# A hybrid decoder layer on 8 cores: first half of the u projection in three sweeps, half of the S5 input tables behind the second half of the normalised tokens

## The chip, the cores and the metric

The kernel runs on the 8 cores of one Trainium2 chip, each with the same program on its own window of the sequence. There is no exchange between the cores. The metric is the time on the device of the slowest core, in microseconds.

## What is computed

One layer (DEPTH 1, 512 tokens, width 1024). The part that the change touches is the start of the token mixing:

```python
shift, scale, gate = adaln(c, mix_mod_w[l], mix_mod_b[l])
h = rmsnorm(x, mix_pre_g[l]) * (1.0 + scale) + shift
proj = h @ w_in                       # a slab of 512 columns each: u, k, v, q, ...
# S5: bb = f * b (complex), bu = bb . u, x_t = a * x_(t-1) + bu_t, y = c . x
bb_re = f_re[..., None] * br - f_im[..., None] * bi
bb_im = f_re[..., None] * bi + f_im[..., None] * br
bu_re = jnp.einsum('gnp,btgp->btgn', bb_re, ug)
bu_im = jnp.einsum('gnp,btgp->btgn', bb_im, ug)
```

Beside S5 there are a sparse attention with a token indexer, a gated linear attention, and behind them a feed-forward layer with a causal convolution. All of it is in float32.

## The kernel before

The layout. A core keeps its window of 512 tokens with the features on the partitions: `hT`, `h_hi` and `h_lo` have NK = 8 blocks k of 128 features by 512 tokens. A large projection is computed from two-part numbers: `h_hi` and `h_lo` are a rounded high part and the rest, and so are the weights (`high_at`, `low_at`). Three products make one (`PARTS`): high weights by high h, low weights by high h, high weights by low h. Weights come as panels of 1 MB, half a slab each (four blocks k). SyncE issues their loads in a fixed order (`LOAD_ORDER`), each one once its slot in SBUF is free. ScalarE makes the high half of a panel (`top`, L633), VectorE or GpSimd the low half (`low_part`, L486).

The order. Every engine has its own queue, written out by hand, and semaphores bind them. There is no planner. At the start of the layer:

- TensorE (one helper, L1478, records nearly all products) transposes x into `hT`, multiplies c by the weights of the modulation (`mod_rows_of(j)`, 16 products of 32 columns by 512 each, j = 0 to 3) and turns each result into columns (`mod_columns(j)`, L1607). j = 0 and 1 serve the first four blocks k of h, j = 2 and 3 the last four. The latter stand inside the first half of the u slab: `channel_slab("u", (0,), in_u, h_split)` at L1667 goes over the four output blocks a, within each over k, and within that over the three products; behind a = 0 and a = 1 come `mod_rows_of(2)` and `(3)`, behind a = 2 the columns. Then come the products of iq and of ik, lr and iw, the second half of u, iqT, the lag products, which wait for `s5_tables`, rows of another modulation, transposes of lag and of the tables (w1), and the k slab. The lag transposes wait for VectorE's low part of ik3, the k slab for `panel_split`, the low half of its first panel. Behind the k slab the state products wait for `ub_in`, the u tokens that went through DRAM.
- ScalarE computes `h_hi` from `hT` (L718, signal `h_top`) once `mod_ready` says that the columns of this half are on `mod` and `pre`.
- VectorE prepares the S5 powers `apw` (apr, api) and `bb`, then `w1_table(0)`, then for each half: it sums the columns of the modulation (L1092 to L1100, `mod_ready`), computes `hT` and `h_lo` block by block (L1106, L1108, `h_whole` and `h_split`). Between the halves stand `w1_table(1)` to `(7)` and the signal `s5_tables`. One table is six operations of 128x256 elements (`cmul`, L980 to L986). Behind the second half come the low half of the second u panel, small operations on the phases (L1117 to L1145), the low part of ik3 (L1132), phase doublings (`ph_double`), the low parts of iqT (L1154) and the low halves of the two k panels.
- GpSimd computes eight steps of output tables (L568 to L574, six operations of 128x256 each). Steps 0 and 1 come early. Step 2 waits for `h_split` to reach 8. Ahead of step 5 it waits for `s5_tables` and copies the own tokens (`h_own`, L561, signal `h_kept`). Behind step 7 it stores u to DRAM (L581) and loads it back by eight transfers (L586, `ub_in`).

Of the kernel before, what the change touches and what calls it, by code (L numbers as in the profile page):

```python
# [16 lines left out]
P = 128  # L17
# [9 lines left out]
BW = 512  # L27
NB = BW // P
# [3 lines left out]
L = P // SP_  # L32
# [40 lines left out]
PAN = count_up(PANELS)  # L73
# [48 lines left out]
def high_slot(p):  # L122
# [4 lines left out]
               for i, p in enumerate(SPLIT)}  # L127
# [3 lines left out]
PARTS = ((0, 0), (1, 0), (0, 1))  # L131
# [7 lines left out]
ACC = count_up([("x", NK), ("u", NB), ("iqT", 2), ("k", NB),  # L139
                ("v", NT), ("q", 1), ("qT", 1), ("gk", 2), ("gq", 1), ("gqT", 1),  # L140
                ("gv", NT), ("gr", 1), ("gl0", 1), ("kt", 2), ("gl1", 1), ("gatt", 2), ("gl2", 1), ("kv", 4),
# [47 lines left out]
def build_program(nc):  # L189
# [19 lines left out]
    with ctx:  # L209
# [24 lines left out]
        h_hi, h_lo = tiles(hi_late_r, NK), tiles(lo_late_r, NK)  # L234
# [145 lines left out]
        def acc(n):  # L380
            return bank[n % 4]
# [71 lines left out]
        def panel_parts(p, width):  # L453

            return [v.rearrange("p (k n) -> p k n", n=width) for v in (high_at(p), low_at(p))]
# [4 lines left out]
        def panel_split(eng, p):  # L460

            if p in LOW_BY_POOL:
                eng.wait_ge(low_pool, LOW_BY_POOL.index(p) + 1)
            else:
                eng.wait_ge(low_dve, LOW_BY_DVE.index(p) + 1)
# [509 lines left out]
        def _(dve):  # L975
            st = Steps(dve, vstep)
# [11 lines left out]
            def lows(first, n):  # L988
                for p in range(first, first + n):
                    low_part(dve, p, low_dve)  # L990
# [86 lines left out]
            def w1_table(i):  # L1077
                t = [r_tmp[:, 1024 * (i % 2) + 256 * n:1024 * (i % 2) + 256 * n + 256].rearrange(
                    "p (g q) -> p g q", g=GP) for n in range(4)]
                a = [p[:, :, L - 1 - i:L - i].broadcast_to([P, GP, SP_]) for p in (apr, api)]  # L1080
                cmul(w1T[:, 0, :, i, :], w1T[:, 1, :, i, :], *a, bb[:, 0], bb[:, 1], t)
# [2 lines left out]
                return v.rearrange("p (s k) -> p s k", s=2)[:, :, 4 * half:4 * half + 4]  # L1084

            acc_read(dve, ACC["x"] + 2 * NT - 1)
            w1_table(0)
            for half in range(2):
                part = slice(4 * half, 4 * half + 4)
                for j in (2 * half, 2 * half + 1):  # L1090
                    dve.wait_ge(mod_cols, j + 1)
                    st.do(dve.tensor_reduce(mod[:, 4 * MOD_SLABS[j]:4 * MOD_SLABS[j] + 4], four_sums(turned_bank(j)),  # L1092
                                            AX.X, ALU.add))
                st.settle()
                st.do(tt_(halves_of(mod[:, :], half), halves_of(mod[:, :], half),
                          halves_of(cols[:, V["mod_b"]:V["mod_b"] + 16], half), ALU.add))
                st.settle()
                if half:
                    dve.sem_inc(slow_out, 1)
                stt(pre[:, part], halves_of(mod[:, :], half)[:, 1], 1.0, cols[:, V["pre"] + 4 * half:V["pre"] + 4 * half + 4],  # L1100
                    ALU.add, ALU.mult).then_inc(mod_ready, 1)
                if half == 0:
                    lows(PAN["u"], 1)
                for k in range(4 * half, 4 * half + 4):
                    dve.wait_ge(h_top, k + 1)
                    ts(hT[:, k], hT[:, k], pre[:, k:k + 1], mod[:, k:k + 1], ALU.mult, ALU.add).then_inc(h_whole, 1)  # L1106
                    dve.wait_ge(h_whole, k + 1)
                    tt_(h_lo[:, k], hT[:, k], h_hi[:, k].bitcast(F32), ALU.subtract).then_inc(h_split, 1)  # L1108
                if half == 0:
                    for i in range(1, L):  # L1110
                        w1_table(i)
                    st.settle()
                    dve.sem_inc(s5_tables, 1)
            lows(PAN["u"] + 1, 1)

            mag, pc, ps = S[17], S[18], S[19]
            st.do(tt_(mag, S[4], S[4], ALU.mult))  # L1117
# [358 lines left out]
        def _(pe):  # L1476
            def mm(dst, w, moving, start, stop, signal=None, **kw):
                ins = pe.matmul(dst, w, moving, start=start, stop=stop, **kw)  # L1478
                if signal is not None:
                    ins.then_inc(signal, 1)  # L1480

            def acc_free(n):
                if n >= 4:
                    acc_copied(pe, n - 4)
# [6 lines left out]

                return panel(first + 2 * k // kt, width)[:, k % (kt // 2)]

            def channel_slab(name, halves=(0, 1), between=None, split=None):

                for half in halves:
                    panel_split(pe, PAN[name] + half)
                    w = panel_parts(PAN[name] + half, BW)
                    for a in range(NB):
                        n = ACC[name] + a  # L1500
                        if half == 0:
                            acc_free(n)
                        for k in range(4):
                            if split and a == 0:
                                pe.wait_ge(split, 4 * half + k + 1)
                            for i, (wp, hp) in enumerate(PARTS):
                                end = half == 1 and k == 3 and i == 2
                                mm(acc(n)[:, :], w[wp][:, k, P * a:P * a + P], (h_hi, h_lo)[hp][:, 4 * half + k],
                                   half == k == i == 0, end, acc_done if end else front_used if half == 0
                                   and a == NB - 1 and k == 3 and i == 2 else None)  # L1510
                        if between:
                            between(half, a)
# [124 lines left out]
            def mod_rows_of(j):  # L1637

                if j >= 2:
                    pe.wait_ge(mod_rows, 2)  # L1640
                    pe.wait_ge(mod_ready, 1)
                for half in range(2):
                    gemv_panel(MOD_PANELS[2 * j + half], mod_bank(j))

            def mod_columns(j):
                pe.wait_ge(mod_rows, j + 1)
                gemv_columns(gemv[:, j % 2], turned_bank(j), mod_cols)
# [9 lines left out]
            for j in range(2):  # L1657
                mod_columns(j)

            def in_u(half, a):  # L1660
                if a < 2:
                    mod_rows_of(2 + a)
                elif a == 2:
                    for j in range(2, 4):
                        mod_columns(j)

            channel_slab("u", (0,), in_u, h_split)  # L1667
            panel_here(pe, PAN["iq"])
            pe.wait_ge(small_here, 32)
            for half in range(2):  # L1670
# [8 lines left out]
                for k in part:  # L1679
                    mm(side(SIDE["lrik"])[0:LRW, :], small[:, k], hT[:, k], k == 0, k == NK - 1,  # L1680
                       side_done if k == NK - 1 else None)
            channel_slab("u", (1,), None, h_split)
            side_copied(pe, SIDE["iq"])
            pe.wait_ge(iq_half, 1)
            for i in range(2):
# [399 lines left out]
```

## Time and profile before

| | |
|---|---|
| median of 3 runs | 475.1 us (474.82 to 475.14) |
| profiled execution | 476.69 us |
| its span, slowest core (core 2) | 474.8 us |
| spans of the 8 cores | 458.9 to 474.8 us |
| TensorE busy | 411.3 us, 87% |
| VectorE busy | 243.8 us, 51% |
| ScalarE busy | 172.2 us, 36% |
| GpSimd busy | 106.6 us, 22% |
| moved by DMA | 108.80 MB, 229 GB/s in the mean |

A row of a timeline gives the start from the span's beginning, the duration, the engine and the line of the kernel, what it writes and reads, how many instructions are merged, and in brackets how long the engine had been idle and what ended that. Matmuls overlap: one may be shown with 0.39 us while the next starts 0.23 us later. The granted clock of TensorE is given as a share of 2.4 GHz, so 0.50 is 1.2 GHz.

### The profile page before, as it was taken

What the parts mean: (1) busy time and instruction counts of PE and PEld (TensorE: products, weight loads), DVE (VectorE), ACT (ScalarE), POOL (GpSimd) and SP (SyncE); (2) the same over time, 40 slices, a digit from 0 to 9 for tenths busy, and PEclk for the clock granted to TensorE, in tenths of its full rate; (3) what the DMA queues carried; (4) which work ended last, traced back from release to release, by engine and by line L of the source; (5) the groups of instructions that cost most, each with busy time, mean ns of one, the idle gap of its engine ahead of it and who ended that gap; (6) DMA issues with size and microseconds to landing.
All of it is one profiled execution on the core that took longest, in us unless ns stands there. A gap on an engine that the chain in (4) does not pass through costs nothing.

```text
span 474.8 us, 5777 instructions; the slowest of 8 cores (458.9 to 474.8 us)
## 1 busy us (share of the span) xinstructions
PE 411.3 (87%) x2204; PEld 231.7 (49%) x2204; DVE 243.8 (51%) x571; ACT 172.2 (36%) x257; POOL 106.6 (22%) x115
## 2 busy tenths in 40 slices
PE   0646989999689987999898999999869599999994
PEld 0514658666466736766433454557547223223431
DVE  2599999994399958110320140137793402444631
ACT  4722154504440213542345435477715311101210
POOL 2580059925100003330500000022734000000000
PEclk9977999999889998999988999999988799999998
DMA  7999523659912464423699997555697999999600
GB/s 216 326 322 322 173 97 135 220 155 241 251 63 90 179 231 211 169 97 127 214 329 328 342 342 281 190 187 186 189 338 253 336 331 351 341 347 358 280 0 22
DMA packets 16715, 108.80 MB, mean 229 GB/s; under 512 B 2128, under 2 KB 2272, under 8 KB 4400
## 3 DMA queue, kind: packets, MB, share of 16 engines
q1 hardware_dynamic: 14560, 103.03, 63.5%
q0 software_dynamic: 1536, 4.48, 3.6%
q10 hardware_dynamic: 592, 0.94, 0.8%
q8 instruction: 17, 0.28, 0.2%
q14 instruction: 10, 0.08, 0.1%
HBM read 106.60 MB, written 1.57 MB: 228 GB/s over the span
## 4 chain that ended last, share of the span: by engine, by line
PE 57%; DMA 12%; DVE 4%; POOL 4%; issue 3%; ACT 1%; SPq 1%; ACTq 0%; DVEq 0%; POOLq 0%
PE bank L1478 54%; DMA h_lo<-panels 5%; DMA u_dram<-r_u 2%; DMA r_u<-u_dram 2%; DMA ring<-panels 2%; PE bank L1593 1%; PE bank L1983 1%; DVE ring_r L486 1%; POOL r_u L586 1%; POOL r_kv L568 1%; POOL r_kv L569 1%; PE bank L1897 1%; SPq L503 1%; DVE r_tmp L1372 1%; POOL r L573 0%
## 5 line engine op out<-in xcount | busy, mean ns | idle before, releaser
L1478 PE MATMUL bank<-ring,r_s 128*128 128x512 f32 x80 | 37.8, 623 | 4.1 <-DMA ring<-panels 3.6
L486 POOL TENSOR_TENSOR ring_r<-ring,highs_r 128x2048 fp32r<-128x2048 f32 x4 | 18.3, 4580 | 98.7 <-ACT highs_r L633 98.7
L1478 PE MATMUL bank<-h_hi_r,highs_r 128*128 128x512 f32 x80 | 34.1, 426 | 7.0 <-DVE h_lo_r L1108 5.8
L1478 PE MATMUL bank<-ring,r 128*64 128x512 f32 (+3 forms) x136 | 37.9, 553 | 0.0
L1439 DVE TENSOR_SCALAR r_s<-bank,cols_sb 128x64 f32<-128x64 f32 x44 | 12.1, 337 | 44.0 <-PE bank L1478 43.9
L1478 PE MATMUL bank<-h_lo_r,highs_r 128*128 128x512 f32 x80 | 32.5, 406 | 0.0
L633 ACT ACTIVATE highs_r<-ring 128x2048 fp32r<-128x2048 f32 x13 | 24.8, 1907 | 20.7 <-DMA ring<-panels 13.2
L1478 PE MATMUL bank<-h_hi_r,ring_r 128*128 128x512 f32 x80 | 32.3, 403 | 0.0
L1478 PE MATMUL bank<-highs_r,h_hi_r 128*128 128x512 f32 (+1 forms) x72 | 28.6, 398 | 0.0
L1593 PE MATMUL bank<-ident,r 128*128 128x128 f32 x44 | 8.9, 385 | 22.0 <-DVE r L1034 16.5
L1478 PEld LDWEIGHTS bank<-ring,r_s 128*128 128x128 f32 x80 | 15.2, 197 | 25.6 <-issue 19.0
L1478 PE MATMUL bank<-highs_r,h_lo_r 128*128 128x512 f32 (+1 forms) x72 | 27.3, 379 | 0.0
L1478 PE MATMUL bank<-ring_r,h_hi_r 128*128 128x512 f32 (+1 forms) x72 | 27.3, 379 | 0.0
L1478 PE MATMUL bank<-highs,r 128*64 128x512 f32 (+1 forms) x80 | 26.9, 602 | 0.0
L1478 PE MATMUL bank<-ring,cpad 128*32 128x512 f32 x160 | 21.6, 623 | 5.1 <-DMA ring<-panels 5.1
L1333 DVE CUSTOM_DVE_ANT_0 r_tmp<-bank,mb 128x512 f32<-128x512 f32 x8 | 5.5, 690 | 38.0 <-PE bank L1478 38.0
L633 ACT ACTIVATE r<-bank 128x512 f32<-128x512 f32 (+1 forms) x26 | 14.3, 601 | 29.1 <-PE bank L1478 29.0
L486 DVE TENSOR_TENSOR ring_r<-ring,highs_r 128x2048 fp32r<-128x2048 f32 x9 | 21.0, 2346 | 7.3 <-ACT highs_r L633 7.2
L1478 PEld LDWEIGHTS bank<-h_hi_r,highs_r 128*128 128x128 f32 x80 | 15.8, 197 | 15.4 <-issue 10.7
L633 ACT ACTIVATE gemv<-bank 128x512 f32<-128x512 f32 x12 | 7.2, 597 | 43.5 <-PE bank L1478 37.4
L1478 PE MATMUL bank<-h_hi,r 128*64 128x512 f32 (+1 forms) x80 | 22.7, 649 | 0.0
L1478 PE MATMUL bank<-h_lo,r 128*64 128x512 f32 (+1 forms) x80 | 21.0, 602 | 0.0
(401 smaller groups left out, 872.9 us busy)
## 6 DMA issues: line engine op xcount, KB each, us to landing
ring<-panels SPq DMA_DIRECT2D x58, 1024.0 KB, 9.2
h_hi<-panels SPq DMA_DIRECT2D x12, 1024.0 KB, 9.9
h_lo<-panels SPq DMA_DIRECT2D x12, 1024.0 KB, 9.4
r<-panels SPq DMA_DIRECT2D x6, 1024.0 KB, 11.4
highs<-panels SPq DMA_DIRECT2D x6, 1024.0 KB, 9.0
r<-x SPq DMA_DIRECT2D x4, 512.0 KB, 9.4
r_kv<-panels SPq DMA_DIRECT2D x2, 1024.0 KB, 13.9
u_dram<-r_u POOLq DMA_DIRECT2D x1, 1024.0 KB, 11.7
```

What stands on the lines that cost most here:

```text
L486: eng.tensor_tensor(low_at(p), panel_at(p), high_at(p).bitcast(F32), ALU.subtract).then_inc(signal, 1)
L503: sp.dma_start(panel_at(p), panels[p]).then_inc(panel_in[slot(p)], 16)
L568: st.do(pool.tensor_tensor(t[0], cT[:, 0], ar, ALU.mult))
L569: st.do(pool.tensor_tensor(t[1], cT[:, 1], ai, ALU.mult))
L586: pool.dma_start(ub[SP_ * j:SP_ * j + SP_, :, :], u_dram[:, :, j, :].rearrange("g p m -> p g m")).then_inc(ub_in, 16)
L633: act.activation(dst, src, ACT.Copy, scale=scale).then_inc(signal, 1)
L1333: dve.tensor_tensor_reduce(logit[:, i % 2], side(n)[:, :], mb, -(DH ** -0.5), 3.0e38, ALU.add, ALU.min, amax[:, i:i + 1]).then_inc(side_ou ...
L1372: tt_(mtmp[:, m], acc(n)[:, :], gate[:, i, m], ALU.mult).then_inc(acc_out[n % 4], 1)
L1439: ts(cb[:, t % 2, r], turned(t)[:, b, s, 2:2 + OWN], col("conv_w", 2 * 2 * NF + ch), col("conv_b", ch), ALU.mult, ALU.add).then_inc(conv_0, 1)
L1478: ins = pe.matmul(dst, w, moving, start=start, stop=stop, **kw)
L1593: ins = pe.transpose(acc(n)[0:size, P * i:P * i + P], src[:, size * i:size * i + size], ident[:, :])
L1897: ins = pe.transpose(side(n)[:, P * j:P * j + P], prob[:, (i - 1) % 2, P * j:P * j + P], ident[:, :])
```

## The change

Three things are edited.

1. TensorE: the first half of the u slab is written out with the kind of product as the outermost loop, then k, then the output block a. All 16 products of high weights by high h come first; they wait for `high_ready` and for `h_top`, not for `h_split`. Then `mod_rows_of(2)`; the 16 products of low weights by high h, ahead of which it waits for `panel_split`; `mod_rows_of(3)`; the 16 products of high weights by low h, with the columns j = 2 and 3 behind the second k. The number of products is the same.
2. VectorE: `w1_table(0)` moves from ahead of the first half to behind it. Between the halves stand tables 0 to 3. Tables 4 to 7 and the signal `s5_tables` stand behind the low half of the second u panel.
3. `channel_slab` has its last two parameters in the other order, and the call for the second half of u is adapted.

```diff
@@ -1084,7 +1084,6 @@
                 return v.rearrange("p (s k) -> p s k", s=2)[:, :, 4 * half:4 * half + 4]
 
             acc_read(dve, ACC["x"] + 2 * NT - 1)
-            w1_table(0)
             for half in range(2):
                 part = slice(4 * half, 4 * half + 4)
                 for j in (2 * half, 2 * half + 1):
@@ -1107,11 +1106,13 @@
                     dve.wait_ge(h_whole, k + 1)
                     tt_(h_lo[:, k], hT[:, k], h_hi[:, k].bitcast(F32), ALU.subtract).then_inc(h_split, 1)
                 if half == 0:
-                    for i in range(1, L):
+                    for i in range(4):
                         w1_table(i)
-                    st.settle()
-                    dve.sem_inc(s5_tables, 1)
             lows(PAN["u"] + 1, 1)
+            for i in range(4, L):
+                w1_table(i)
+            st.settle()
+            dve.sem_inc(s5_tables, 1)
 
             mag, pc, ps = S[17], S[18], S[19]
             st.do(tt_(mag, S[4], S[4], ALU.mult))
@@ -1491,7 +1492,7 @@
 
                 return panel(first + 2 * k // kt, width)[:, k % (kt // 2)]
 
-            def channel_slab(name, halves=(0, 1), between=None, split=None):
+            def channel_slab(name, halves=(0, 1), split=None, between=None):
 
                 for half in halves:
                     panel_split(pe, PAN[name] + half)
@@ -1657,14 +1658,25 @@
             for j in range(2):
                 mod_columns(j)
 
-            def in_u(half, a):
-                if a < 2:
-                    mod_rows_of(2 + a)
-                elif a == 2:
-                    for j in range(2, 4):
-                        mod_columns(j)
-
-            channel_slab("u", (0,), in_u, h_split)
+            w = panel_parts(PAN["u"], BW)
+            for i, (wp, hp) in enumerate(PARTS):
+                if i == 0:
+                    pe.wait_ge(high_ready, 1)
+                elif i == 1:
+                    panel_split(pe, PAN["u"])
+                for k in range(4):
+                    pe.wait_ge((h_top, h_split)[hp], k + 1)
+                    for a in range(NB):
+                        n = ACC["u"] + a
+                        if i == k == 0:
+                            acc_free(n)
+                        mm(acc(n)[:, :], w[wp][:, k, P * a:P * a + P], (h_hi, h_lo)[hp][:, k], i == k == 0, False,
+                           front_used if i == 2 and a == k == 3 else None)
+                    if i == 2 and k == 1:
+                        for j in range(2, 4):
+                            mod_columns(j)
+                if i < 2:
+                    mod_rows_of(2 + i)
             panel_here(pe, PAN["iq"])
             pe.wait_ge(small_here, 32)
             for half in range(2):
@@ -1679,7 +1691,7 @@
                 for k in part:
                     mm(side(SIDE["lrik"])[0:LRW, :], small[:, k], hT[:, k], k == 0, k == NK - 1,
                        side_done if k == NK - 1 else None)
-            channel_slab("u", (1,), None, h_split)
+            channel_slab("u", (1,), h_split)
             side_copied(pe, SIDE["iq"])
             pe.wait_ge(iq_half, 1)
             for i in range(2):
```

## Rows read from the trace of the kernel before

**Rows 1.** The page: busy time, share and instructions of TensorE.

```profile
PE 411.3 (87%) x2204; PEld 231.7 (49%) x2204; DVE 243.8 (51%) x571; ACT 172.2 (36%) x257; POOL 106.6 (22%) x115
```

**Rows 2.** Chain that ended last, in order of time: start us, us, what.

```profile
87.20 2.65 POOL r_kv L569
...
97.68 11.66 DMA u_dram<-r_u
...
124.53 3.49 PE bank L1478 x64
```

**Rows 3.** Timeline, TensorE: start us, us, engine, line, operation, [idle before].

```profile
39.38 0.77 PE L1478 MATMUL bank<-h_hi_r,highs_r 128*128 128x512 f32 x1 [5.84 <-DVE h_lo_r L1108]
...
43.73 1.92 PE L1478 MATMUL bank<-r,cpad 128*32 128x512 f32 x16
...
53.28 1.03 PE L1607 MATMUL bank<-ident,gemv 128*128 128x128 f32 x8
...
90.70 0.47 PE L1478 MATMUL bank<-h_hi_r,highs_r 128*128 128x512 f32 x1
...
109.38 0.66 PE L1607 MATMUL bank<-ident,gemv 128*128 128x128 f32 x4 [1.09 <-ACT gemv L633]
...
120.13 1.06 PE L1478 MATMUL bank<-ring,cpad 128*32 128x512 f32 x8
124.53 4.40 PE L1478 MATMUL bank<-r_u,r 128*64 128x64 f32 x96 [3.33 <-DMA r_u<-u_dram]
```

**Rows 4.** Timeline, ScalarE, 35 to 62 us, columns as in rows 3.

```profile
35.55 2.91 ACT L718 ACTIVATE h_hi_r<-r_kv,mod,pre 128x512 fp32r<-128x512 f32 x4
...
58.69 2.93 ACT L718 ACTIVATE h_hi_r<-r_kv,mod,pre 128x512 fp32r<-128x512 f32 x4 [7.58 <-DVE pre L1100]
```

**Rows 5.** Windows, TensorE: stretch, span us, busy (instructions), granted clock, DMA share, GB/s.

```profile
30.00:31.00 1.00, 1.00 (x8) 0.50 1.14 410
...
42.00:43.00 1.00, 1.00 (x5) 0.87 0.99 360
126.00:127.00 1.00, 1.00 (x24) 0.50 1.15 336
135.00:136.00 1.00, 1.00 (x4) 0.50 0.00 0
```

**Rows 6.** Timeline, VectorE, 29 to 87 us, columns as in rows 3.

```profile
29.25 0.83 DVE L980 TENSOR_TENSOR r_tmp<-apw,r_s 128x256 f32<-128x256 f32 x1
...
33.98 0.24 DVE L1092 TENSOR_REDUCE mod<-bank 128x4 f32<-128x16 f32 x2
...
35.68 2.37 DVE L486 TENSOR_TENSOR ring_r<-ring,highs_r 128x2048 fp32r<-128x2048 f32 x1 [0.81 <-ACT highs_r L633]
...
42.70 0.42 DVE L980 TENSOR_TENSOR r_tmp<-apw,r_s 128x256 f32<-128x256 f32 x1
...
57.89 0.26 DVE L1092 TENSOR_REDUCE mod<-bank 128x4 f32<-128x16 f32 x2
...
81.25 0.62 DVE L1142 TENSOR_TENSOR sc<-sc 128x16 f32<-128x16 f32 x1
...
82.39 0.16 DVE L1145 TENSOR_SCALAR sc<-sc 128x16 f32<-128x16 f32 x1
...
84.40 4.95 DVE L486 TENSOR_TENSOR ring_r<-ring,highs_r 128x2048 fp32r<-128x2048 f32 x2
```

**Rows 7.** Timeline, GpSimd, 24 to 81 us, columns as in rows 3.

```profile
24.88 0.86 POOL L568 TENSOR_TENSOR r_u<-r_u,apw 128x256 f32<-128x256 f32 x1 [4.42 <-DVEq L1069]
...
29.88 0.70 POOL L568 TENSOR_TENSOR r_u<-r_u,apw 128x256 f32<-128x256 f32 x1
...
64.45 2.62 POOL L568 TENSOR_TENSOR r<-r_u,apw 128x256 f32<-128x256 f32 x1 [28.54 <-DVE h_lo_r L1108]
...
79.24 1.09 POOL L561 COPY r_s<-r_kv 128x1024 f32<-128x1024 f32 x1
80.50 0.70 POOL L568 TENSOR_TENSOR r_kv<-r_u,apw 128x256 f32<-128x256 f32 x1 [0.17 <-issue]
```

## Prediction

> **What bounds the kernel now.** I read the busy shares first: TensorE is busy 87% of the span, so nearly everything that delays it is seen in the total [rows 1]. Next the chain that ended last, in order of time. Its part before 135 us is not TensorE work: it is GpSimd's output tables (80.5 to 97 us), the store of u to DRAM, its issue and load back, and then TensorE's state products at 124.53 us [rows 2]. TensorE had been idle for 3.33 us there, waiting for that load [rows 3]. So two paths meet at 124.53 us: GpSimd with its two transfers, which ends last, and TensorE's k slab, which is 3.3 us earlier. Then I read VectorE, GpSimd, ScalarE and TensorE by their timelines from 24 to 124 us, to see what feeds each path. After 124.53 us every transfer that I see waited for follows a slot that TensorE frees, so a shift at this point should last to the end.
>
> **First half of u, in three sweeps.** Before, the first product waits for the first low part of h and starts at 39.38 us [rows 3]. The first sweep needs only the high parts. ScalarE begins them at 35.55 us, 0.73 us each (2.91 for four) [rows 4], so TensorE can start at about 36.4. From 39.38 to the columns at 53.28 us it works through 36 products of u and 32 of the modulation in 13.9 us [rows 3]; in the new order 40 products stand there, four more of 0.23 us, and some of the switching between the two kinds goes: 14.6 us, columns at 51.0, their eight transposes (1.03) done at 52.0. The clock is at its lower level after the idle time in front and rises 3 us after the start [rows 5]; this is in the 13.9 already. The low half of the weights is ready on VectorE at 38.05 (35.68 plus 2.37), long before the second sweep at 43. The modulation's panels were waited for neither at 43.73 nor at 48.52 us; the last of the five panels being loaded stops moving near 47 us, and the last modulation panel is one ahead of it. I cost that wait at nothing, at 1.5 us if it appears.
>
> **VectorE up to the second half of h.** Table 0 goes from 29.25 us, where it took 4.73 us (to 33.98) beside GpSimd's work, to behind the first half of h. At its old place it cost nothing, since ScalarE's copy of the u panel ends at 35.65 anyway [rows 4, 6]; at the new place it costs a table alone: seven took 15.2 us (42.70 to 57.89), 2.17 each [rows 6]. Four now end at 51.4, so the columns at 52.0 are what is late next. Before, TensorE had finished them at 54.3 and VectorE came at 57.89 [rows 3, 6]. The second half of the modulation is then 5.9 us earlier: high parts at 52.8 (58.69 before [rows 4]), last low part at 58.5 (64.4 before, where GpSimd's idle time ends [rows 6, 7]), low half of the second u panel to 60.8. That panel's slot is freed when the last modulation rows are done, 1.5 us earlier than before, so it lands by 57 and hides.
>
> **Tables 4 to 7 and their price.** These now run on VectorE from 60.8 us, when GpSimd, released at 58.5, computes its output tables from the same apw. GpSimd's first operation beside the low half takes 2.62 us [rows 7], to 61.2. Beside each other, from 29.25 to 33.98 us, a VectorE table took 4.73 us [rows 6] and a GpSimd step 5.00 us (24.88 to 29.88) [rows 7]. Alone a table takes 2.17. These are the two ends: 8.7 or 18.9 us for the four. I take the contended row, as it is the same instructions on both engines, for as long as GpSimd has work: its three steps end at 61.2 + 4.15 + 2 x 5.0 = 75.3, when it stops at its wait for all eight tables. By then 14.1/4.73 = 3.0 tables are done, and the last runs alone: 77.5. So the signal comes at 77.5 us (before, 57.9, when nobody wanted it until 79.24 [rows 6, 7]).
>
> By the Trainium skill ("SBUF — State Buffer", section "SBUF: two separate sides") the port pair of GpSimd and VectorE is an exclusive lock for a whole instruction, also for a VectorE operation with two SBUF inputs. If each pair of operations fully took turns at the pace that each has otherwise (0.34 and 0.60 us between starts), it would cost 0.94 us and not the 0.78 us of the row; the signal would come some 2 us later. The row has the duration, and I use it.
>
> **Who stands behind the signal.** GpSimd: copy of h_own (1.09), steps 5 to 7, the store of u. Before, the steps and what leads to the store took 80.50 to 97.68 us, 17.2 us, in which two operations took about 2.6 us each beside VectorE's low halves of k instead of 0.65 [rows 2, 7]. Those halves now come behind the steps, so 13.3 us are left: the steps run from 78.8 to 91.3 and the store goes out at 92.1. Store, issue and load took 26.8 us (97.68 to 124.53) [rows 2]; u would be back at 118.9. This path gains 5.6 us. TensorE: its lag products wait for the signal too, so what it had gained beyond that ends here. VectorE itself: everything queued behind the tables. That is the phase recurrence, the low part of ik3, two phase doublings (67.07, when GpSimd's long operation ends, to 82.55: 15.5 us, most of it beside GpSimd), two low parts of iqT (1.3) and the low half of the first k panel (2.3) [rows 6]. The queue starts at 78.6, when the copy of h_own ends. Until 91.3 it gets through 13.1 us of the 15.5; the 2.4 left take about 1.0 alone (a short operation then takes 0.16 instead of 0.62 us). So 92.3, with iqT 93.6, low half of k at 95.9.
>
> **TensorE's k slab** needs that half. Before it started at 90.70 us with nothing to wait for [rows 3]; now its lag transposes wait for ik3 (to 84.9) and the slab waits till 96.0: 5.3 us later than before. After some 6 us of idle time the clock is at its lower level, as it was at 39.38 us after 5.84 idle [rows 3, 5]; twelve products and the switch behind them took 4.35 us there (39.38 to 43.73) and 2.86 from 90.70, so 1.5 us more. One wait inside the slab (1.09 us ahead of the transposes at 109.38 [rows 3]) goes, since ScalarE's copy is then in time. The slab, 90.70 to 121.2, ends at 121.2 + 5.3 + 1.5 - 1.1 = 126.9. u is back since 118.9, so the state products start at 126.9, 2.4 us later than before. But they start without idle time. At 124.53 the clock fell to 0.5 and 64 products took 3.49 us, the next 32 at full clock 0.91 (4.40 for all 96) [rows 2, 3, 5]; at full clock the 64 take 1.82, which gives 1.67 back. VectorE's reading of the states, and all behind it, is 2.4 - 1.67, or 0.7 us later.
>
> **Sum**: 5.3 + 1.5 - 1.1 - 3.3 (the old idle time) - 1.67 = +0.7 us. The profiled execution took 476.69 us, span 474.8 and 1.9 around it, 1.6 above the median of 475.1. On its own time the changed kernel comes to 477.4, on the median to 475.8. What a measurement of this kernel can tell from no change is about 0.2%, 0.95 us.
>
> **Rivals.**
> Port without a price (0.15). If tables 4 to 7 cost 8.7 us, VectorE gives the signal at 69.5, GpSimd isn't held up, and its steps 5 to 7 (again with the two long operations) end near 91; the k slab starts at 88.7 and ends at 118, and u is back at 118.5. TensorE goes on at 118.5 instead of 124.53: 469.1 us. For it: both engines have long stretches in which their operations are short. Against it: the row from 29.25 to 33.98.
> Columns late (0.2), the one that ends slower. Place: TensorE in the first sweep and the first modulation rows. From 29.70 to 33.5 us it was busy and its clock stayed at 0.5 [rows 5]. If it stays low for the last nine products of the sweep, 0.43 instead of 0.23 us each, the columns end at 53.8. Above 51.4 every microsecond goes through VectorE's queue to the k slab undiminished, so it decides at once: +1.8, 477.6 us. Against it: in the row behind 39.38 the same products raised the clock in 3 us.
> VectorE's queue shorter (0.12). If the short operations of the recurrence and doublings slip between GpSimd's instead of waiting for them, the k slab starts at 94.2 and the end is 474.0 us; GpSimd's end at 91.3 is the floor. For it: operations of 0.16 us stand among those of 0.62 in the same stretch. Against it: the 15.5 us of before are made by the same pair of queues.
> My forecast has 0.53, from 474.6 to 477.0: a second drop of the clock at 134 us, which costs 1.4 us before [rows 5], may go or grow.
>
> **How the numbers follow.** Faster by over 0.2%: 0.15 from the first, 0.07 from the third, 0.05 from the forecast's lower end: 0.27. Slower: 0.2 and 0.18 of the forecast: 0.38. Within: 0.35. The range leaves out the first rival and a tail of the second: 472.0 to 478.8.
>
> **What the profile would show.** Products of u from 36.4; columns end near 52; VectorE's tables 4 to 7 at 0.8 us an operation from 61, the last one at 0.4; GpSimd idle some 2 us ahead of h_own; store of u near 92; TensorE idle 6 us before the k slab and not before the states, which run at full clock. Wrong would be: tables 4 to 7 at 0.4 us throughout, a k slab before 92 us, a state stage that still waits for u, or modulation rows that wait for their panel near 47 us.

## The result, and the profile after

The changed kernel takes 480.9 us in the median (480.33 to 481.65), the kernel before beside it 475.1 (474.82 to 476.73): ratio 1.0116, with a 95% interval of 1.0083 to 1.0149. So it is slower by 5.8 us, where +0.7 was forecast. The profiled execution took 480.88 us; its slowest core is core 0, not core 2 as before. In some executions of every kernel the cores of one die, or of both, showed a lower granted clock and took some per cent longer, and these are left out of all times, ratios and mean spans here, though not of the 481.3 us that the expectations name for the changed kernel. A mean span below is the mean over the cores that remain, and is set against the same mean of the kernel before on the same chip (467.6, 466.6 and 467.7 us on three chips; the changed kernel has 474.9).

The busy line of the page, which answers to [rows 1], and the spans of the cores, after:

```profile
PE 413.8 (86%) x2204; PEld 232.9 (49%) x2204; DVE 244.7 (51%) x571; ACT 172.3 (36%) x257; POOL 104.4 (22%) x115
```
```profile
core 0: 479.1 us, clock 0.944
...
core 2: 469.1 us, clock 0.957
...
core 6: 478.0 us, clock 0.944
...
```

The spans of before, for the same cores:

```profile
core 0: 463.0 us, clock 0.960
...
core 2: 474.8 us, clock 0.951
...
core 6: 468.2 us, clock 0.960
...
```

Busy times hardly moved. Core 2, whose rows the forecast was made from, got 5.7 us shorter; core 0 got 16 us longer. The mean of the eight spans went from 466.0 to 474.7. What the change did differs from core to core. Not all of that is the change's doing, as the span of one core also differs between executions of one kernel: core 2 took from 458.8 to 473.4 us in other executions of the kernel before, on several chips.

TensorE's timeline after, core 0 (columns as in [rows 3]):

```profile
36.48 5.44 PE L1479 MATMUL bank<-h_hi_r,highs_r 128*128 128x512 f32 x16 [2.00 <-ACT highs_r L633]
41.85 1.92 PE L1479 MATMUL bank<-r,cpad 128*32 128x512 f32 x16
43.70 3.96 PE L1479 MATMUL bank<-h_hi_r,ring_r 128*128 128x512 f32 x16
47.59 1.92 PE L1479 MATMUL bank<-ring,cpad 128*32 128x512 f32 x16
...
51.42 1.03 PE L1608 MATMUL bank<-ident,gemv 128*128 128x128 f32 x8
...
85.16 1.08 PE L1728 MATMUL bank<-ident,work 128*128 128x128 f32 x4 [2.42 <-DVE gemv_r L1133]
...
96.31 0.50 PE L1479 MATMUL bank<-h_hi_r,highs_r 128*128 128x512 f32 x1 [3.74 <-DVE ring_r L486]
...
127.35 3.02 PE L1479 MATMUL bank<-r_u,r 128*64 128x64 f32 x96
```

The sweeps start 2.9 us earlier than the first product of before [rows 3], neither the modulation's panels nor the low half of the weights is waited for, and the columns are ready at 52.4. Then come waits of 2.42 and 3.74 us ahead of the k slab, and none ahead of the state products, which run all 96 in 3.02 us.

VectorE and GpSimd after, core 0, answering to [rows 6, 7]:

```profile
52.05 0.17 DVE L1091 TENSOR_REDUCE mod<-bank 128x4 f32<-128x16 f32 x1 [0.76 <-PE bank L1608]
...
61.12 0.87 DVE L980 TENSOR_TENSOR r_tmp<-apw,r_s 128x256 f32<-128x256 f32 x1
61.91 0.86 DVE L981 TENSOR_TENSOR r_tmp<-apw,r_s 128x256 f32<-128x256 f32 x1
...
75.83 0.41 DVE L980 TENSOR_TENSOR r_tmp<-apw,r_s 128x256 f32<-128x256 f32 x1
...
93.96 4.49 DVE L486 TENSOR_TENSOR ring_r<-ring,highs_r 128x2048 fp32r<-128x2048 f32 x2
```
```profile
58.98 2.73 POOL L568 TENSOR_TENSOR r<-r_u,apw 128x256 f32<-128x256 f32 x1 [24.22 <-DVE h_lo_r L1107]
...
78.24 1.04 POOL L561 COPY r_s<-r_kv 128x1024 f32<-128x1024 f32 x1 [2.61 <-DVEq L1115]
...
92.87 0.84 POOL L581 DMA_DIRECT2D u_dram<-r_u  x1 [0.78 <-PE bank L1734]
98.12 5.02 POOL L586 DMA_DIRECT2D r_u<-u_dram  x8 [4.41 <-DMA u_dram<-r_u]
```

Tables 4 to 6 run beside GpSimd at 0.79 us from start to start; table 7, once GpSimd waits, at 0.34. GpSimd then waits 2.61 us for the signal. VectorE reaches the low halves of k at 93.96 us; in the kernel before it did so at 84.40 [rows 6]. The chain that ended last, which answers to [rows 2] (start us, us, what), now goes through VectorE and not through the store of u:

```profile
75.03 0.88 DVE r L986
...
93.96 4.49 DVE ring_r L486 x2
...
114.95 0.60 ACT gemv L633
...
116.25 13.21 PE bank L1479 x119
```

Granted clock of TensorE, core 0, after (windows, columns as in [rows 5]):

```profile
97.00:98.00 1.00, 1.00 (x6) 0.92 0.00 0
98.00:99.00 1.00, 1.00 (x3) 0.50 0.00 0
101.00:102.00 1.00, 1.00 (x5) 0.87 0.92 168
134.00:135.00 1.00, 0.00 (x0) 1.00 0.65 180
```

The low clock at the start of the slab is there. The drop near 135 us of [rows 5] isn't on core 0. Before, core 2 alone had one there; after the change core 6 has one (0.50 from 138 to 140 us).

The forecast used the start of the state products as core 2 has it. On the other cores it looks different. Before, cores 0, 3 and 5:

```profile
118.88 3.02 PE L1478 MATMUL bank<-r_u,r 128*64 128x64 f32 x96
```
```profile
119.52 3.02 PE L1478 MATMUL bank<-r_u,r 128*64 128x64 f32 x96
```
```profile
124.79 5.35 PE L1478 MATMUL bank<-r_u,r 128*64 128x64 f32 x96 [3.56 <-DMA r_u<-u_dram]
```

After, cores 3 and 2:

```profile
127.21 3.02 PE L1479 MATMUL bank<-r_u,r 128*64 128x64 f32 x96
```
```profile
125.72 3.02 PE L1479 MATMUL bank<-r_u,r 128*64 128x64 f32 x96
```

Before, only cores 1, 2 and 5 waited for u (1.50, 3.33 and 3.56 us), and only 2 and 5 had their state products at the low clock. The other five went from the slab to the states without a wait. They had no idle time to give back. From before to after the start of the state products moves by +8.5, +4.7, +1.2, +7.7, +8.5, +1.4, +8.1 and +6.4 us on cores 0 to 7, +5.8 in the mean (121.2 to 127.0), and the k slab by +6.0 (89.7 to 95.7).

So of the 16.1 us by which core 0 got longer, 8.5 stand ahead of the state products and 7.6 behind them; core 2 lost 1.2 ahead of them and got back 6.9 behind. Much of what lies behind arises in one stretch of 50 products from about 165 us on. Core 0 took 14.7 us for it before and 19.1 after, core 2 18.8 and 15.0. The slow passages begin with a wait for a panel of weights, which some cores have and others don't, and a wait for ScalarE and a low clock follow. The products behind that wait, before on cores 0 and 2, then after on cores 0 and 2:

```profile
164.85 3.70 PE L1478 MATMUL bank<-ring,r_s 128*128 128x512 f32 x8 [0.18 <-DMA ring<-panels]
```
```profile
173.75 3.70 PE L1478 MATMUL bank<-ring,r_s 128*128 128x512 f32 x8 [1.53 <-DMA ring<-panels]
```
```profile
174.48 3.70 PE L1479 MATMUL bank<-ring,r_s 128*128 128x512 f32 x8 [1.31 <-DMA ring<-panels]
```
```profile
171.69 3.70 PE L1479 MATMUL bank<-ring,r_s 128*128 128x512 f32 x8 [0.17 <-DMA ring<-panels]
```

### The profile page after: what moved, and what is told of

It reads as the page before. It is cut to its first block, busy times and chain, and to the rows that moved or that the text cites. A ratio compares the mean times of both kernels' runs of the same rounds, so it can differ in the third digit from the quotient of the medians.

```text
span 479.1 us, 5778 instructions; the slowest of 8 cores (469.1 to 479.1 us)
## 1 busy us (share of the span) xinstructions
PE 413.8 (86%) x2204; PEld 232.9 (49%) x2204; DVE 244.7 (51%) x571; ACT 172.3 (36%) x257; POOL 104.4 (22%) x115
## 4 chain that ended last, share of the span: by engine, by line
PE 63%; DVE 17%; DMA 11%; issue 4%; ACT 4%; SPq 1%; ACTq 0%; DVEq 0%
PE bank L1479 58%; DMA h_lo<-panels 5%; DMA ring<-panels 4%; DVE ring_r L486 3%; PE bank L1594 2%; DMA cols_sb<-cols 1%; DVE r_tmp L983 1%; DVE r_tmp L980 1%; DVE r_tmp L982 1%; PE bank L1995 1%; DVE r_tmp L981 1%; ACT highs_r L633 1%; SPq L503 1%; PE bank L1909 1%; ACT r L663 1%
## 5 line engine op out<-in xcount | busy, mean ns | idle before, releaser
L486 POOL TENSOR_TENSOR ring_r<-ring,highs_r 128x2048 fp32r<-128x2048 f32 x4 | 18.3, 4582 | 95.4 <-ACT highs_r L633 95.4
L1479 PE MATMUL bank<-h_hi_r,highs_r 128*128 128x512 f32 x80 | 32.7, 443 | 6.9 <-DVE ring_r L486 4.9
L1479 PE MATMUL bank<-h_lo_r,highs_r 128*128 128x512 f32 x80 | 30.4, 408 | 0.0
L1479 PE MATMUL bank<-h_hi_r,ring_r 128*128 128x512 f32 x80 | 30.2, 408 | 0.0
L1594 PE MATMUL bank<-ident,r 128*128 128x128 f32 x44 | 7.8, 351 | 21.6 <-DVE r L1034 16.2
L486 DVE TENSOR_TENSOR ring_r<-ring,highs_r 128x2048 fp32r<-128x2048 f32 x9 | 20.4, 2288 | 7.0 <-ACT highs_r L633 6.9
L1479 PEld LDWEIGHTS bank<-h_hi_r,highs_r 128*128 128x128 f32 x80 | 16.8, 212 | 14.0 <-DVE ring_r L486 5.4
```

The costliest lines, as they stand in the source:

```text
L486: eng.tensor_tensor(low_at(p), panel_at(p), high_at(p).bitcast(F32), ALU.subtract).then_inc(signal, 1)
L1594: ins = pe.transpose(acc(n)[0:size, P * i:P * i + P], src[:, size * i:size * i + size], ident[:, :])
```

## Experiments

The theory after the result: the loss ahead of the state products is the late k slab and nothing else. VectorE brings the low half of k late because tables 4 to 7 stand in its queue at the contended price; this passes undiminished on each core that had no slack at the join. Rivals: that the sweeps hurt; that the place of the tables matters in some other way than through the k slab; and that the store of u, not the slab, holds the states. The table gathers the readings: first products of the k slab and the state products over the cores, and the change of the mean span against the kernel before on the same chip.

| kernel | k slab starts | state products start | mean span | time, ratio |
|---|---|---|---|---|
| before | 88.3 to 91.1 | 118.9 to 124.8 | 0 | 475.1 |
| changed | 94.4 to 97.1 | 125.7 to 129.1 | +7.6 | 480.9, 1.0116 |
| sweeps alone | 88.3 to 90.9 | 119.3 to 122.7 | -0.7, again -0.8 | |
| tables alone | 95.7 to 99.1 | 127.0 to 130.0 | +7.2, again +7.8 | |
| doublings first | 94.4 to 96.5 | 124.9 to 127.5 | +7.0 | 479.4, 1.0124 |
| GpSimd's steps 2 to 4 left out | 85.6 to 88.2 | 116.5 to 119.1 | -2.7 | 470.1, 0.9923 |
| lows first | 83.7 to 86.6 | 125.7 to 129.1 | +6.9 | |
| phases between scores | 84.1 to 87.2 | 113.5 to 119.8 | -3.9, again -3.6 | |
| the same, tables as before | 88.6 to 90.8 | 119.0 to 121.4 | +0.4 | |
| phases between, store early | 83.9 to 86.9 | 113.0 to 116.0 | -2.8 | 470.1, 0.9926 |
| store early alone | 88.7 to 95.7 | 124.0 to 125.6 | +4.6 | 477.7, 1.0097 |

(Times are medians of several executions, and each ratio is against the kernel before on the same chip: 475.1 us for the changed kernel, 473.7 for the other four. The mean over a die's four cores has a standard deviation of 0.3 to 1.4 us from one die and execution to the next. For the changed kernel the mean of the three values of before, 467.3, is taken; for "tables as before" the starts are those of cores 4 to 7.)

**The sweeps alone** (the change without its edit 2):

```diff
             acc_read(dve, ACC["x"] + 2 * NT - 1)
+            w1_table(0)
@@
-                    for i in range(4):
+                    for i in range(1, L):
                         w1_table(i)
-            lows(PAN["u"] + 1, 1)
-            for i in range(4, L):
-                w1_table(i)
-            st.settle()
-            dve.sem_inc(s5_tables, 1)
+                    st.settle()
+                    dve.sem_inc(s5_tables, 1)
+            lows(PAN["u"] + 1, 1)
```

> Only the three sweeps of u on TensorE; VectorE's order as before (table 0 ahead of the first half of h, tables 1 to 7 between the halves). Theory (VectorE's queue behind the tables is the cause): the columns end near 52 us and nobody uses it, since VectorE comes at 57.9; h's second half at 58.7, k slab of TensorE at 88 to 91 us as before; 475.1 us, within 1.5. Rival (the sweeps themselves slow TensorE or its clock): near the 481.3 us of the changed kernel.

> The sweeps alone, timed beside the tables alone. Theory (the sweeps feed nothing that is late, since tables 1 to 7 still stand ahead of the second half of h): the same as before within 1 us, mean of the core spans 0 to 1 us below before, state products at 119 to 123 us. Rival (a part of the loss is in the sweeps): 477 us or more.

**The tables alone** (the kernel before with edit 2, the reverse of the diff above, and no sweeps):

> Only the split of the tables on VectorE; the first half of u in the old loop. Theory: VectorE's tables 0 to 3 end at 51.4 but the columns come at 54.3 us, so the whole queue of VectorE is 2.2 us later than in the changed kernel: low half of the first k panel at 98, k slab at 98.2 us, 483 us (481.5 to 485). Rival (sweeps at fault): 475 to 477 us.

> The split of the tables alone, timed beside the sweeps alone. Theory (the whole loss comes from here): k slab at 95.5 to 99.5 us, state products at 127 to 130, 7 to 9 us later than before in the mean; mean of the core spans 7 to 9.5 us above before, time 480 to 483.5 us. Rival (the loss needs both parts): under 478 us.

State products of the sweeps alone, core 0; then the k slab's first product with the tables alone, core 0:

```profile
121.97 3.02 PE L1478 MATMUL bank<-r_u,r 128*64 128x64 f32 x96 [0.96 <-DMA r_u<-u_dram]
```
```profile
97.43 0.80 PE L1479 MATMUL bank<-h_hi_r,highs_r 128*128 128x512 f32 x1 [4.94 <-DVE ring_r L486]
```

The sweeps alone move nothing beyond 1 us, the tables alone carry the whole loss. The mean spans say so in both runs. Single times are few: 472.8 and 476.1 us for the sweeps, beside 477.8 and 475.3 to 475.6 of before, and one of 481.6 for the tables. With the sweeps alone five cores of eight wait for u, 0.6 to 1.7 us, where three did before. Which cores wait changes from one execution to the next: cores 0, 1, 3, 5 and 7 in the first run of the sweeps alone, 0, 2, 5, 6 and 7 in the second. Sweeps bring the columns earlier, but behind its tables VectorE comes to them at 57.74 us, as in [rows 6].

**Doublings first** (the kernel before, with two phase doublings moved ahead of the low halves of k; tables and sweeps untouched). It delays the k slab by another hand:

```diff
-            for m in (1, 2):
+            for m in (1, 2, 4, 8):
                 ph_double(m)
@@
-            for m in (4, 8, 16, 32):
+            for m in (16, 32):
                 ph_double(m)
```

> The kernel before, with the phase doublings 4 and 8 moved ahead of the low halves of k, neither tables nor sweeps touched. Only the k slab's low half comes later, by some 8.5 us (86.8 to 95.4). Theory (a late k slab alone makes the loss, and goes to the end on every core): k slab at 93.5 to 96, as in the changed kernel, state products at 124 to 127.5, mean of the cores 4.5 to 6.5 us above before's 467.6. Rival (a k slab that is 5 us late is covered by the wait for u, the prediction's view): mean within 1.5 us of before.

```profile
95.89 0.80 PE L1478 MATMUL bank<-h_hi_r,highs_r 128*128 128x512 f32 x1 [5.17 <-DVE ring_r L486]
```

Core 0. The k slab comes at the times of the changed kernel, behind the same wait, and so does the end: +7.0 in the mean (4.5 to 6.5 had been expected), ratio 1.0124 [1.0097, 1.0150]. The state products are 5.1 us later than before, so some 2 of the 7.0 arise behind them. Nothing about tables or sweeps is needed for the loss: a late low half of k suffices.

**GpSimd's steps 2 to 4 left out** (the changed kernel; part of the S5 output isn't computed). It takes away what the tables collide with:

```diff
+                if 2 <= j < 5:
+                    continue
                 st.do(pool.tensor_tensor(t[0], cT[:, 0], ar, ALU.mult))
```

> The changed kernel with GpSimd's output-table steps 2, 3 and 4 left out (their part of the S5 output is not computed), so that VectorE's tables 4 to 7 run alone. It measures the price of the company by itself. Theory: tables 4 to 7 take 8.7 us instead of 16.7, the signal s5_tables comes at 70 instead of 77.8 us, the k slab starts at 88 to 89.5 us instead of 94.4 to 97.1, mean of the cores 6 to 7.5 us below the changed kernel's 474.9. Rival (VectorE would be late anyway): k slab above 93.

```profile
88.15 0.50 PE L1481 MATMUL bank<-h_hi_r,highs_r 128*128 128x512 f32 x1 [1.74 <-DVE ring_r L486]
```

Core 0. The slab comes 9.1 us earlier than in the changed kernel in the mean of the cores (86.6 against 95.7), its wait for VectorE is still there but short, and the mean span falls by 10.9 us to 2.7 under before. I had expected the slab at 88 to 89.5 us and a fall of 6 to 7.5, so I undersized this. The time is not a price of the contention alone, since GpSimd also brings the store of u earlier here.

**Lows first** (the changed kernel, with the low parts of ik3 and iqT and the low halves of k moved ahead of the phase work):

```diff
+            n, part = SIDE["lrik"], slice(DI, 2 * DI)
+            ...
+            lows(PAN["k"], 1)
+            lows(PAN["k"] + 1, 1)
             mag, pc, ps = S[17], S[18], S[19]
```

> The changed kernel, with the low parts of ik3, iqT and of the two k panels directly behind table 7 and ahead of the phase recurrence and doublings. Theory: the k slab starts at 87.5 to 89 us instead of 94.4 to 97.1; but the phases are then all behind it, the first score comes at about 112 us as in the changed kernel, so TensorE stalls some 8 us inside the slab (folded(1), near 105) and the state products start near 125: 478 to 481 us. Rival (the time is lost elsewhere, in transfers behind 130 us): k slab earlier, time unchanged at 481.3.

Core 0:

```profile
113.61 1.11 PE L1608 MATMUL bank<-ident,gemv 128*128 128x128 f32 x4 [10.72 <-ACT gemv L633]
```

The k slab starts 10 us earlier than in the changed kernel (83.7 to 86.6 us, where 87.5 to 89 were expected), and TensorE then waits 10.7 us inside it, where some 8 were expected: ScalarE's copy stands behind the scores, which stand behind VectorE's phase work. VectorE's queue is the limit here; this order of it only changes which consumer waits.

**Phases between scores** (lows first, and the phase work cut into pieces between VectorE's scores):

```diff
+                if h == 0:
+                    phase_start()
+                elif h == 1:
+                    ph_double(1)
+                    ph_double(2)
+                    ph_double(4)
+                elif h == 3:
+                    ph_double(8)
+                ...
+                elif h == 6:
+                    phase_end()
```

> As e3, with the phase work cut into pieces between VectorE's eight score operations. Theory: k slab at 87.5 to 89 us, no long stall in it, state products at 117 to 120 us instead of 125.7 to 129.1 (unless u is back later, at up to 122): 471 to 474 us. Rival (transfers behind 130 us are the cause): 479 to 481 us.

> The kernel with the phase work between the scores and the store of u at its old place, beside the one above, timed. Theory: k slab at 84 to 87 us, state products at 114 to 120 with waits for u of up to 4 us on most cores; mean of the core spans 2.5 to 4 us below before; time 470 to 472.5 us. If the early store is worth what the earlier pair of runs says, this is 0 to 1.5 us slower than with it. Rival: without the early store the cores that wait longest set the time, which is then at 473 or more.

Core 3:

```profile
119.84 4.42 PE L1492 MATMUL bank<-r_u,r 128*64 128x64 f32 x96 [3.51 <-DMA r_u<-u_dram]
```

Now neither wait is there, and u is what is late, on seven of eight cores by 0.4 to 3.5 us. The two times are 471.6 and 470.9 us; the means are 3.9 and 3.6 us under before.

**The same with the tables as before** (all eight between or ahead of the halves of h):

> As phases between scores (sweeps, low halves of k and low parts of ik3 and iqT ahead of the phase work, the phase work between the scores), but all eight tables between the halves of h, as before the change. It asks what the split of the tables is worth once the k slab no longer waits for VectorE. Theory: with all tables between the halves the second half of h comes some 6 us later, as in the kernel with the sweeps alone, where TensorE reached the k slab at 88.3 to 90.9 us; the k slab starts there again with nothing to wait for, the state products at 118 to 121 us, and u is back about then. Mean of the core spans 1 us below before to 1 us above it, so 2 to 4 us longer than with the split. Rival (the split itself buys nothing, only the order of the low halves counts): k slab at 84 to 87, state products at 113 to 117, mean as with the split, some 3 us below before.

Core 6:

```profile
120.93 4.57 PE L1491 MATMUL bank<-r_u,r 128*64 128x64 f32 x96 [3.17 <-DMA r_u<-u_dram]
```

The k slab waits for nothing but starts some 4 us later than with the split, every core waits for u, and the mean is +0.4. This mean rests on five dies that lie between 466.9 and 470.2 us. So the split is worth about 4 us once the k slab doesn't pay for it. Alone it costs 7, in this order it earns 4.

**Store early** (the store of u ahead of GpSimd's step 5 instead of behind step 7), on the kernel with the phases between the scores and on the kernel before:

```diff
                     pool.sem_inc(w2_moved, 1)
+                    for a in range(NB):
+                        acc_copied(pool, ACC["u"] + a)
+                    pool.dma_start(u_dram ..., r_u ...).then_inc(u_store, 16)
@@
-            for a in range(NB):
-                acc_copied(pool, ACC["u"] + a)
-            pool.dma_start(u_dram ..., r_u ...).then_inc(u_store, 16)
```

> As e4, and GpSimd issues the store of u behind the copy of h_own, ahead of its steps 5 to 7, instead of behind them. In e4 seven of eight cores wait for u ahead of the state products, 0.4 to 3.5 us. Theory (the join at the state products has two paths, and with the k slab early it is the store and load of u that come last): store near 79 us instead of 97, load issued near 96, no wait for u, state products at 113.5 to 117 us, mean of the cores 1 to 2 us below e4's 463.7. Rival (transfers are hidden anyway): no change against e4.

> The kernel before, with the store of u ahead of GpSimd's steps 5 to 7 and nothing else. It measures what the wait for u is worth there. In the profile of before three cores of eight wait for u, 1.5, 3.3 and 3.6 us, five don't. Theory (the 3.3 us belong to a few cores): mean of the cores lower by 1.0 (467.6 to 466.6), the slowest core lower by 0 to 2 us. Rival (the prediction's view, all cores wait some 3.3 us): mean lower by 3.3.

With the phases between the scores no core waits for u any more, and the ratio is 0.9926 [0.9902, 0.9951]: 470.1 us, 3.6 under the kernel before on this chip. The states start 2.1 us earlier than without the early store, but the mean span shows no gain over it (-2.8 against -3.9 and -3.6, on different chips), where 1 to 2 us had been expected. The trace shows where the 2.1 us go. Core 1, the products behind the first 96 of the states:

```profile
121.72 1.98 PE L1492 MATMUL bank<-r_u,r 128*64 128x64 f32 x32 [4.16 <-DVE r_tmp L1202]
```

They wait for VectorE, which still has phase work and scores ahead of them, 3.4 to 4.2 us on the eight cores. They start at 121.5 us in the mean, and at 121.8 without the early store. VectorE is the later path here, and u back earlier buys 0.3 us at this point.

On the kernel before, I had expected a mean 1.0 us lower, and it is 4.6 us higher. Nobody waits for u, and yet the states start 3.6 us later. Core 2, TensorE, then VectorE and GpSimd:

```profile
110.69 1.12 PE L1607 MATMUL bank<-ident,gemv 128*128 128x128 f32 x4 [4.06 <-ACT gemv L633]
```
```profile
103.53 1.66 DVE L985 TENSOR_TENSOR r_ph<-r_tmp 128x512 f32<-128x512 f32 x1
...
108.10 0.48 DVE L1174 TENSOR_SCALAR work<-r_kv,iw 128x512 f32<-128x512 f32 x1
```
```profile
97.28 5.03 POOL L586 DMA_DIRECT2D r_u<-u_dram  x8 [0.71 <-POOL r L578]
...
103.02 1.62 POOL L593 TENSOR_TENSOR r_s_r<-r_s,qtok_r 128x512 fp32r<-128x512 f32 x1
```

GpSimd no longer stands idle between store and load, so its operations fall beside VectorE's doublings; in the last one three of six operations take 1.10 to 1.66 us instead of 0.69. From the end of the low halves of k to the first score VectorE needs 20.4 us on every core, and 17.4 in the kernel before: 3 us more. On core 2 the last doubling makes 1.9 of them (5.7 us against 3.9); the rest arises in the earlier ones, of which more now stands beside GpSimd's steps. TensorE's wait inside the slab grows with it from 1.09 us [rows 3] to 4.06, and behind that the clock is low (0.57 in the mean from 110 to 114 us). The old store with its wait had kept GpSimd out of VectorE's way. That is not the whole loss on every core. Ahead of the slab TensorE waits for a panel, 1.2 to 3.9 us where it was 0.9 to 1.7 before, and on cores 1, 3, 4 and 7, where it is 2.6 or more, the slab itself starts late (91.8 to 95.7 us); on core 1 nothing is left of the wait inside it. Whether the early transfer of u holds that panel back was not tried.

## Why the prediction was wrong, point by point

- **First half of u**: right. First product 36.48 (36.4), columns done at 52.4 (52.0), no wait for a panel. The clock was up by 40 us. The rival of late columns didn't come.
- **Second half of h**: right. High parts at 53.21 (52.8), last low part from 58.20 (its end 58.5 in the forecast), low half of u to 61.1 (60.8).
- **Tables 4 to 7**: right. 4.9 us a table beside GpSimd (4.73 taken), the last alone; the signal at 78.1 (77.5). By the lock of the Trainium skill ("SBUF — State Buffer", "SBUF: two separate sides") and full turns, a pair would cost 0.94 us by my estimate; a pair took 0.79, and the measurement decides. Over 18 pairs that would have been nearer 3 us on the signal than the 2 that I wrote.
- **GpSimd and u**: store at 92.87 (92.1), right. Behind it the path was mis-sized, in the change's favour: the 26.8 us taken from before held a store of 11.7 us and loads of 9.1 from issue to landing, and here they took 5.0 and 4.5. So u was back near 108 us and not at 118.9; nobody waited for it.
- **VectorE's queue and the k slab**: right in mechanism and size. 94.4 to 97.1 over the cores (96.0), low clock at the start as expected (it cost 2.0 us in the mean, 1.5 in the sum), the wait at 109 gone. On core 2 the state products came at 125.72 (126.9) in 3.02 us and ended at 128.74, beside 128.93 before: for that core the sum was right up to here.
- **The sum**: here it failed. "5.3 + 1.5 - 1.1 - 3.3 (the old idle time) - 1.67 = +0.7": all five terms were read on the slowest core, and the last two were taken as if every core had them. In the profiled execution of before the idle time was there on three cores of eight, 8.39 us in all or 1.05 in the mean, and the low clock on two, where it cost 1.4 and 2.3 us or 0.5 in the mean. The loss falls on all. Over the eight cores the slab starts 6.0 us later (5.3 in the sum) and takes 0.9 more (1.5 - 1.1 = 0.4): 6.0 + 0.9 - 1.05 = +5.8 at the state products, as measured. The size of the first term belongs to the same step: before, the slab of the five cores without slack started as early as 88.3 us, and VectorE now lets all eight start at about the same time, so these five lose 6.8 us there and core 2 4.3. At the state products they had been 3.6 to 5.7 us ahead of core 2, and now stand 0.3 to 3.3 behind it. The metric is the slowest of eight, and after the change another core sets it.
- **From there to the end**: "a shift at this point should last" held only at first, and the reason given for it, that every awaited transfer follows a slot that TensorE frees, left out that a later TensorE can wait longer for its panels. Between the two profiled executions the mean shift is +5.8 at the start of the states and +5.3 from 135 to 170 us. It grows by 1.3 near 175 us, where four cores of before and five of the changed kernel wait 1.2 us or more for a panel, by 1.7 up to 265, where they wait for panels again, and ends at 8.7. With the sweeps alone, where the states start 0.3 us earlier than before, 1.0 us is added behind them too, so a part of this is how one execution differs from another: the profiled execution of before has a mean span of 466.0, and 467.3 is the mean of the others. Why the panels are late on some cores stays open.
- **The range** ended at 478.8 because no rival had cores without slack. With the two last terms struck out the sum is 475.1 + 5.7 = 480.8, beside 480.9 measured. That agreement is in part luck, given the terms just named and the open part behind the states.

## What to carry to other kernels

Where two paths meet and one engine was idle, read the join on every core before its slack is booked as a gain: the slowest core is likely to be one of those with slack, as waiting there is part of what makes it the slowest (here 3.33 us on core 2, when five of eight cores had none). A loss falls on all cores, slack pays back only those that have it. And where work is moved behind a signal, look at the whole queue of the engine that gets it: here the same move cost 7 us or earned 4, by what stood between it and the k slab.

## What was not expected of the hardware

- VectorE and GpSimd at 128x256 operations side by side kept one pace, 0.79 us for a pair, through three tables and three steps (alone 0.34, and 0.60 to 0.74 between starts), so the pair takes less than the two in turn and more than either.
- On core 0 TensorE's clock didn't fall during the 3.74 us of idle time ahead of the slab but behind it: still 0.92 from 97 to 98 us, up to 1.7 us after the first product, then 0.50 till 101. On the other seven, idle for 4.8 to 6.3 us, it fell while TensorE was still idle; on core 1 (slab from 95.31 us) it was 0.54 from 94 to 95.
- After the store of u GpSimd was idle for 4.0 to 5.0 us over the cores (store at 90.9 to 93.6 us), 4.0 to 4.7 with the doublings first (store at 91.4 to 93.5), but 8.1 to 11.2 in the kernel before (store at 95.4 to 97.7). It is the same transfer. The time of the store alone doesn't decide: with the sweeps alone it was 5.17 on core 2 (store at 96.95 us) and 8.9 to 10.0 on the others. Which traffic makes the difference was not tried.
- An idle GpSimd is worth something to VectorE: with GpSimd at work in what had been 8 to 11 us of idle time behind the store, three VectorE operations of the last doubling took 1.6 to 2.4 times as long on core 2, which makes 1.9 of the 3 us by which VectorE came later to the first score.
